# Softmax on 128 folded key columns, feed-forward tiles of up to four blocks, layer 1 divided at block 10

### What is the reference?

```python
for l in range(DEPTH):                       # 2 layers, D_MODEL 1024, D_FF 2816
    x = x + 0.5 * swiglu(rms_norm(x, ffn1_norm[l]), ...)
    z = rms_norm(x, mix_norm[l]) @ w_in[l]   # q, k, v | u, v of a gate | pool input
    y_attn = sliding_window_attention(q, k, v, attn_sinks[l])
    ...                                      # y_gmlp, y_pool
    x = x + concat(y_attn, y_gmlp, y_pool) @ w_out[l]
    x = x + 0.5 * swiglu(rms_norm(x, ffn2_norm[l]), ...)
return rms_norm(x, final_norm)

def sliding_window_attention(q, k, v, sinks):     # BLOCK = WINDOW = 128, 8 heads
    ...                                           # kb, vb: previous and own block, 256 keys
    rel = qi + BLOCK - kj                         # query position - key position
    band = (rel >= 0) & (rel < WINDOW)            # 128 of the 256 keys for each query
    ...
    m = jnp.maximum(jnp.max(scores, axis=-1, keepdims=True), sink)
    p = jnp.exp(scores - m)
    p = p / (jnp.sum(p, axis=-1, keepdims=True) + jnp.exp(sink - m))
```

### What was edited?

For each unit, the valid columns of the two key blocks are laid over each other: where a key of the previous block is valid it replaces the score of the own block, which is not valid there. Maximum, exponential, scaling and transpose then work on 128 columns for each head, and after the transpose two multiplications on GpSimd with 0/1 masks make the two key blocks again. Feed-forward tiles take up to four blocks (512 columns); norms and mixer keep three. Layer 1 is divided at block 10 instead of 9. The first feed-forward of layer 1 starts with three weight chunks per tile (`lead`), as that of layer 0 did with four. The last quarter's tail tiles become (10,13), (13,15), (15,17), (17,18).

```diff
-SPLIT = 9
+SPLITS = [9, 10]
...
-        Pm = sb("Pm", [128, 2, 512], BF16)
+        Pm = sb("Pm", [128, 2, 256], BF16)
...
-        stm = sb("stm", [128, 2, MXT], F32)
+        stm = sb("stm", [128, 2, 512], F32)
...
-        def ffn(fid, hb0, b0, b1, mode, tail=None):
-            tl = split_tiles(b0, b1)
+        def ffn(fid, hb0, b0, b1, mode, tail=None, lead=0):
+            tl = split_tiles(b0, b1, 4)
...
-                if fid == 0 and hb0 == 0 and c0 == 0:
-                    j0 = NWS
+                if lead and c0 == 0:
+                    j0 = lead
                     ws = [load_gu(j) for j in range(j0)]
...
-                P.add("dve", [lambda e: e.tensor_tensor(out=S3(), in0=S3(), in1=mk.unsqueeze(1).broadcast_to([128, 2, 256]), op=ALU.add)],
-                      t_dve(512), rd=[rmk], wr=[s])
-                P.add("dve", [lambda e: e.tensor_reduce(out=sv(0), in_=S3(), axis=AX.X, op=ALU.max, negate=True)],
-                      t_dve(512), rd=[s], wr=[sm])
+                P.add("dve", [lambda e: e.copy_predicated(out=half(1), mask=wide(0).bitcast(mybir.dt.uint16), data=half(0))],
+                      t_dve(256), rd=[rmk], wr=[s])
+                if b == OWNB:
+                    P.add("dve", [lambda e: e.tensor_tensor(out=half(1), in0=half(1), in1=wide(128), op=ALU.add)],
+                          t_dve(256), rd=[rmk], wr=[s])
+                P.add("dve", [lambda e: e.tensor_reduce(out=sv(0), in_=half(1), axis=AX.X, op=ALU.max, negate=True)],
+                      t_dve(256), rd=[s], wr=[sm])
...
-                P.add("sp", [lambda e: e.dma_start_transpose(out=PTs[:, pt.i, :, :], in_=Pm[:, pm.i, :])], 1.2,
+                P.add("sp", [lambda e: e.dma_start_transpose(out=PTs[:, pt.i, 2:4, :], in_=Pm[:, pm.i, :])], 0.8,
                       rd=[pm], wr=[pt], sem=pm, xpose=True)
+                P.add("pool", [lambda e, kb=kb: e.tensor_tensor(out=PTs[:, pt.i, 2 * kb:2 * kb + 2, :], in0=PTs[:, pt.i, 2:4, :], in1=wide(256 + kb * 128), op=ALU.mult)
+                               for kb in range(2)], 2 * t_pool(256), rd=[rmk], wr=[pt], lag=2.5)
...
-                      t_mm(*[256] * 4), rd=pts + rs(rVP, b - base - 1, b - base), wr=[o], lag=3.0)
+                      t_mm(*[256] * 4), rd=pts + rs(rVP, b - base - 1, b - base), wr=[o], lag=0.5)
...
+            sp = SPLITS[l]
+            fin = l == DEPTH - 1
+            norm_half(l, sp, l * 24, direct=l == 0)
+            ffn(2 * l, l, l, sp, "silu", lead=NWS if l == 0 else 3)
...
+            ffn(2 * l + 1, sp, sp, NB, "silu", tail=[(10, 13), (13, 15), (15, 17), (17, 18)] if fin else None)
```

More of the change, by code:

```diff
@@ L475, in tv @@
             return ap.rearrange("p (b t) -> p b t", t=128)
-        tiles0 = split_tiles(0, SPLIT) + split_tiles(SPLIT, NB)
+        tiles0 = split_tiles(0, SPLITS[0]) + split_tiles(SPLITS[0], NB)
         loads = []
@@ L810, in unit @@
             def unit(b, ty, gi, pt):
-                mk = masks[:, 256:512] if b == OWNB else masks[:, 0:256]
                 q0, q1 = (b - ob0) * 128, (b - ob0 + 1) * 128
@@ L814, in unit, with half, wide @@
                 s, E, pm, sm = pG.new(), pE.new(), pPm.new(), psm.new()
-                def S3():
-                    return gb(s).rearrange("p (i k) -> p i k", i=2)
+                def half(kb):
+                    return gb(s).rearrange("p (i k) -> p i k", i=2)[:, :, kb * 128:(kb + 1) * 128]
                 def sv(a, n=2):
                     return smb[:, sm.i, a:a + n]
+                def wide(a0):
+                    return masks[:, a0:a0 + 128].unsqueeze(1).broadcast_to([128, 2, 128])
                 sc = l * 8 + gi * 4 + ty * 2
@@ L833, in unit @@
                       0.1, rd=[rcb], wr=[sm])
-                P.add("act", [lambda e, i=i: e.activation(out=Eb[:, E.i, i, :], in_=gb(s)[:, i * 256:(i + 1) * 256], func=AF.Exp,
+                P.add("act", [lambda e, i=i: e.activation(out=Eb[:, E.i, i, 0:128], in_=half(1)[:, i, :], func=AF.Exp,
                                                           bias=sv(2 + i, 1), scale=1.0, accum_out=sv(6 + i, 1)) for i in range(2)]
                       + [lambda e: e.activation(out=sv(8), in_=sv(4), func=AF.Exp)],
-                      2 * (t_act(256, 1) + 0.1) + 0.25, rd=[s], wr=[E, sm], func="exp")
+                      2 * (t_act(128, 1) + 0.1) + 0.25, rd=[s], wr=[E, sm], func="exp")
                 P.add("dve", [lambda e: e.tensor_tensor(out=sv(10), in0=sv(6), in1=sv(8), op=ALU.add)], 0.1, wr=[sm])
                 P.add("dve", [lambda e: e.reciprocal(out=sv(12), in_=sv(10))], 0.18, wr=[sm])
[L840 to L843, removed]
-                P.add("sp", [lambda e: e.dma_start_transpose(out=PTs[:, pt.i, :, :], in_=Pm[:, pm.i, :])], 1.2,
+                P.add("pool", [lambda e: e.tensor_tensor(out=Pm[:, pm.i, :].rearrange("p (i j) -> p i j", i=2), in0=Eb[:, E.i, :, 0:128],
+                                                         in1=sv(12).unsqueeze(2).broadcast_to([128, 2, 128]), op=ALU.mult)],
+                      t_pool(256), rd=[E, sm], wr=[pm])
+                P.add("sp", [lambda e: e.dma_start_transpose(out=PTs[:, pt.i, 2:4, :], in_=Pm[:, pm.i, :])], 0.8,
                       rd=[pm], wr=[pt], sem=pm, xpose=True)
+                P.add("pool", [lambda e, kb=kb: e.tensor_tensor(out=PTs[:, pt.i, 2 * kb:2 * kb + 2, :], in0=PTs[:, pt.i, 2:4, :], in1=wide(256 + kb * 128), op=ALU.mult)
+                               for kb in range(2)], 2 * t_pool(256), rd=[rmk], wr=[pt], lag=2.5)
             def pv(b, gi, pts, o):
@@ L890, in mixer @@
             if not first:
-                src = SPLIT - 1 - l
+                src = SPLITS[l] - 1 - l
                 P.add("pool", [lambda e: e.tensor_copy(out=KP[:, 0, 0:128], in_=KP[:, 0, src * 128:(src + 1) * 128]),
@@ L965, in build_program @@
         for l in range(DEPTH):
-            norm_half(l, SPLIT, l * 24, direct=l == 0)
-            ffn(2 * l, 0, l, SPLIT, "silu")
+            sp = SPLITS[l]
+            fin = l == DEPTH - 1
+            norm_half(l, sp, l * 24, direct=l == 0)
+            ffn(2 * l, l, l, sp, "silu", lead=NWS if l == 0 else 3)
             consts_layer(l)
[L969 to L978, removed]
+            norm_half(sp, NB, l * 24, lag=0.0 if l else 6.0)
+            ffn(2 * l, sp, sp, NB, "tanh")
+            mixer(l, l, sp, l + 1, l, True)
+            norm_half(l + 1, sp, l * 24 + 16)
+            ffn(2 * l + 1, l + 1, l + 1, sp, "tanh")
+            mixer(l, sp, NB, sp, sp - 1, False)
+            norm_half(sp, NB, l * 24 + 16)
+            if fin:
+                final(split_tiles(OWNB, sp))
+            ffn(2 * l + 1, sp, sp, NB, "silu", tail=[(10, 13), (13, 15), (15, 17), (17, 18)] if fin else None)
         P.schedule()
@@ L1068, in _prep_core @@
     qi = np.arange(128)[:, None]
[L1069 to L1075, removed]
+    kj = np.arange(128)[None, :]
+    later = kj > qi
+    first = np.where(later, MASKV, 0.0) if part == 0 else np.zeros((128, 128))
+    masks = np.concatenate([later, first, qi > kj, qi <= kj], axis=1).astype(f)
     wins = np.array([2, 4, 8, 16], dtype=f)
```

### Where does the old version spend its time?

One profiled execution on the slowest core, in us unless ns is written; L12 is line 12 of the kernel. 1 busy time (PEld: TensorE's weight loads), 2 busy tenths in 40 slices (PEclk: granted clock), 3 DMA queues, 4 the chain that ended last, 5 costly groups with the idle time before them and its releaser, 6 DMA issues.

```text
span 2414.2 us, 48466 instructions; the slowest of 8 cores (2401.7 to 2414.2 us)
## 1 busy us (share of the span) xinstructions
PE 2341.3 (97%) x15664; PEld 1510.2 (63%) x15664; DVE 1450.2 (60%) x3083; ACT 809.1 (34%) x1827; POOL 652.1 (27%) x798
## 2 busy tenths in 40 slices
PE   6999999999999999999999999999999999989997
PEld 3566666655667666666666666766666776656664
DVE  5633456977656985733354337488656589573335
ACT  4311245433255443411131114643215644241114
POOL 1300223433224443300131113243313344340001
PEclk9999999999999999999999999999999999999999
DMA  8544335554435674444444444556444566354443
GB/s 214 94 71 66 66 64 88 78 79 81 70 58 97 99 100 65 76 68 69 66 76 76 73 72 70 82 84 98 74 64 70 87 103 106 55 127 69 68 68 99
DMA packets 145397, 198.75 MB, mean 82 GB/s; under 512 B 78080, under 2 KB 112000, under 8 KB 144512
## 3 DMA queue, kind: packets, MB, share of 16 engines
q0 software_dynamic: 66640, 159.93, 42.1%
q1 hardware_dynamic: 78512, 35.73, 7.2%
HBM read 329.83 MB, written 8.39 MB: 140 GB/s over the span
## 4 chain that ended last, share of the span: by engine, by line
PE 88%; DMA 3%; issue 3%; DVE 2%; POOL 2%; ACT 2%; SPq 0%; DVEq 0%; POOLq 0%; ACTq 0%
PE PS L469 88%; DMA s_PTs<-s_Pm 2%; POOL s_accb L550 1%; ACT s_sqb L527 1%; DMA s_X<-xT 0%; DVE PS L560 0%; POOL s_Pm L840 0%; DVE s_H L570 0%; POOL s_sqb L553 0%; POOL s_accb L546 0%; ACT s_Eb L834 0%; ACT PS L558 0%; DVE s_aT L611 0%; ACT L558 0%; DVE s_stm L608 0%
## 5 line engine op out<-in xcount | busy, mean ns | idle before, releaser
L469 PE MATMUL PS<-s_H,s_FW 128*128 128x384 bf16 (+1 forms) x8448 | 1340.8, 318 | 14.1 <-DVE s_H L570 7.9
L469 PEld LDWEIGHTS PS<-s_H,s_FW 128*128 128x128 bf16 x8448 | 825.0, 98 | 483.5 <-issue 27.5
L469 PE MATMUL PS<-s_aT,s_FW 128*128 128x384 bf16 (+1 forms) x4264 | 674.3, 316 | 12.0 <-DVE s_X L624 6.1
L469 PEld LDWEIGHTS PS<-s_aT,s_FW 128*128 128x128 bf16 x4264 | 413.2, 98 | 247.8 <-issue 22.0
L611 DVE TENSOR_TENSOR s_aT<-s_stm,PS 128x384 bf16<-128x384 f32 x528 | 278.9, 529 | 470.9 <-PE PS L469 459.6
L624 DVE SCALAR_TENSOR_TENSOR s_X<-PS,s_X 128x384 f32<-128x384 f32 (+1 forms) x776 | 402.1, 528 | 158.2 <-PE PS L469 154.7
L603 ACT ACTIVATE s_stm<-PS 128x384 f32<-128x384 f32 (+1 forms) x264 | 127.0, 482 | 701.5 <-PE PS L469 698.7
L469 PE MATMUL PS<-s_H,s_MW 128*128 128x384 bf16 (+2 forms) x1632 | 253.7, 313 | 0.0
L640 POOL DMA_DIRECT2D s_FW<-wdn x128 | 93.6, 731 | 573.3 <-PE PS L469 551.2
L632 POOL DMA_DIRECT2D s_FW<-wgu x176 | 98.7, 561 | 493.3 <-PE PS L469 456.5
L606 ACT ACTIVATE s_stm<-PS 128x384 f32<-128x384 f32 (+1 forms) x264 | 121.9, 464 | 290.6 <-PE PS L469 260.6
(11 more groups left out here) (74 smaller groups left out, 1147.5 us busy)
## 6 DMA issues: line engine op xcount, KB each, us to landing
s_FW<-wgu POOLq DMA_DIRECT2D x176, 512.0 KB, 5.9
s_FW<-wdn POOLq DMA_DIRECT2D x64, 384.0 KB, 5.4
s_FW<-wdn POOLq DMA_DIRECT2D x64, 320.0 KB, 4.6
s_MW<-win POOLq DMA_DIRECT2D x24, 512.0 KB, 5.6
s_MW<-wout POOLq DMA_DIRECT2D x16, 512.0 KB, 5.7
s_X<-xT SPq DMA_DIRECT2D x5, 1536.0 KB, 19.3
out<-s_X SPq DMA_DIRECT2D x6, 768.0 KB, 3.7
out<-s_X SPq DMA_DIRECT2D x6, 512.0 KB, 5.1
```

The source lines that it names most:

```text
L469: return lambda e: e.matmul(out(), lhsT=lhsT(), rhs=rhs(), start=start, stop=stop)
```

### How fast was the old version?

| | |
|---|---|
| median of 3 runs | 2410.71 us (2408.41 to 2413.52) |
| profiled execution | 2415.76 us, span 2414.2 us on its slowest core |
| TensorE matmul busy | 2341.3 us, 97% |
| VectorE, ScalarE, GpSimd busy | 1450.2, 809.1, 652.1 us |
| mask addition, 512 columns (L826) | 132 times 692 ns |
| maximum, 512 columns (L828) | 132 times 682 ns |
| exponential, 256 columns (L834) | 264 times 472 ns |
| scaling on GpSimd, 512 columns (L840) | 132 times 1038 ns |
| granted TensorE clock | 0.9 or more of 2.4 GHz in all 40 slices, 0.995 over the core's span |

### What was expected?

The prediction took TensorE to bound the kernel, busy 2341.3 of 2414.2 us. It booked only 44 us saved on feed-forward matmuls, with the other terms at nothing or cancelling: 2411 - 44 = 2367 us, range 2345 to 2394.

### Did it help?

Run time went down by 0.93%.

The changed kernel took 2393.93 us (median of seven runs), the kernel before 2412.95 us beside it: ratio 0.9907, 95% interval 0.9891 to 0.9923. The change is worth 22 us by the ratio and 19 us by the medians, where 44 us were forecast.

What follows compares the result with a forecast made beforehand.

Steps and rivals of the forecast that it cites:

- TensorE as the bound: Whole kernel: TensorE bounds it, busy 2341.3 of 2414.2 us, with the granted clock at 2.4 GHz in every slice.
- Tiles of up to 512 columns: Feed-forward products: replaced matmuls take 960 us, the 4144 of 512 columns 916 us at 221 ns each; 44 us saved.
- The early start: Start of layer 1 with three weights: may return some of 7.9 us spent waiting for normalised blocks; cancelled, nothing booked.
- the later start of tiles that need two norm tiles: Feed-forward tiles of four blocks: they need two norm tiles before starting; taken to cancel the early start's gain.
- The softmax: Attention: less work on VectorE and ScalarE, more on GpSimd; TensorE waits only 5.2 us for transposes, so nothing booked.
- The forecast's risk: GpSimd, waiting for transposes before masking, loses twice 48.2 us more, passed to TensorE through late weights: 2463 us; slower 0.05.

### Why the prediction went the right way with the wrong size

The measured cause. The kernel got faster by 0.93% (22 us by the ratio) because tiles of four blocks and a division of layer 1 at block 10 with an early start took waits, and a little work, off TensorE, while the order that the scheduler made from the shorter estimates of the softmax on folded columns (the fold) gave part of it back. In the two profiles TensorE's matmuls at their own prices take 5.5 us less and its waiting 18.3 us less. On the kernel before, division and early start together measured 13 us. Tiles of four on top of these brought 18 us without the fold and 27 us with it. The fold then cost 8 us with tiles of four and 18 us with tiles of three. The parts depend on each other and don't simply add up.

That the forecast had the direction right is in good part luck: the one saving that it booked is nearly absent, and the gain came from waits for which it had booked nothing.

TensorE as the bound: right. It was busy 97% of the span before and 98% after, and every gain was a change of its busy or its idle time.

Tiles of up to 512 columns, 44 us booked on matmul time: mis-sized. The count was right: 4144 matmuls of 384 and 2072 of 256 columns became 4144 of 512. The price was read from the busy time of each shape, 169 and 125 ns, and 221 ns was estimated from these for 512 columns. The busy time of a shape counts the tail of a pipelined matmul in full wherever another shape follows: in a stretch of 180 us that TensorE filled, the shapes' busy times add up to 195.0 us, and over the whole span to 2497.6 us where TensorE itself was busy 2341.3 us. From one start to the next a matmul takes 162.5, 109.1 and 215.8 ns at 384, 256 and 512 columns: 0.423, 0.426 and 0.421 ns a column. Nearly nothing is lost on a small tile, and the replaced work went from 899.5 to 894.3 us. The term was 5 us instead of 44 us.

The Trainium skill, "TensorE: Matmul & The Clock Gate", section "Wait — 56ns, not 53.3ns?", gives N/2.4 GHz and about 2.5 ns from start to start at the full clock; worked out from it, my estimate is 162.5, 109.2 and 215.8 ns at these sizes. The traces agree within 0.1 ns. The Trainium skill, "Perfetto Trace Analysis", section "Identifying the Most-Contended Engine", says that matmul busy time is not a good measure of how close a kernel is to its roofline, because matmuls are pipelined and look smaller in the trace. Here they look larger than their turn (326 against 162.5 ns), and the busy time misled about a price, not about the roofline.

What tiles of four brought beyond these 5 us: not foreseen. With the tiles at three blocks in the changed kernel TensorE's busy time was 12.1 us longer and its idle time 11.6 us longer. From start to start 5.2 us of the difference is the matmuls' own time and 20.3 us is waiting, part of it too short to show as idle. Among the waits are those for VectorE to empty PSUM (7.0 and 5.3 us against 2.5 and 1.2 us). That larger tiles give VectorE more time per buffer is the likely reading, but it was not tried alone.

The early start, which was to return some of 7.9 us of waits for normalised blocks, and the later start of tiles that need two norm tiles were let cancel at nothing, and the division at 10 was not priced at all: wrong. Of the 7.9 us, 5.9 us lie in the first 100 us, in layer 0, where a start in layer 1 cannot reach them. The division closes the 9.5 us gap at the last feed-forward: with the division back at 9 the idle time there was 8.5 us again. The likely reason is that the last mixer has a block less and the feed-forward beside it a block more. It opens one of 9.4 us where layer 1 begins, because that group now holds a block which layer 0 finishes last; so alone it measured 4 us, within its uncertainty. The early start closes that one too, and the pair measured 13 us. It also makes three of layer 1's four groups multiples of four blocks: with the division back at 9 the whole change was worth nothing that can be measured (ratio 0.9993).

The softmax, booked at nothing because TensorE waited only 5.2 us for its transposes: wrong, and on the side that the forecast named as its risk, though not by its mechanism. The forecast's risk was GpSimd's waiting for transposes before the new multiplications, passed on to TensorE through late weights. TensorE's only waits for weights in the changed kernel, 5.1 us, lie in the first 100 us, long before the first transpose. With the multiplications left out the ratio was the same, 0.9907. That kernel in the order made from the estimates of before took 2372.58 us instead of 2388.40 us (the gain of the gate's norm was in bf16 there, which left its instruction at 479 ns), and TensorE's idle time beside the mixers fell from 19.1 to 8.0 us. In the complete kernel, where no instruction differed but the order, the estimates of before gave 2382.20 us instead of 2393.93 us, 6 us by the ratio. So the order costs about 6 of the 8 us that the fold lost there. What the multiplications cost beside it is not shown. The shorter estimates let the scheduler place the units closer, while the transposes' landing fell only from 4.3 to 3.5 us (median) when their size was halved: units then meet in the transposes, and GpSimd waited 66.8 us for them in the kernel without multiplications, 32.5 us in the better order. That the close placing works through the transposes is my reading of these waits; that the order costs the time is shown.

### What carries over to other kernels?

The busy time of a group of pipelined matmuls is no price: take the time from one start to the next, at each size, before a saving is booked on shape. When a scheduler orders tasks by estimates, a change of one stage's estimates reorders all engines, and that can cost more than the shorter instructions bring; try the new instructions in the old order too. Look whether a change of a division puts a late block into an early group, and give the engine other work until it is there.

### What was not expected of the hardware?

Halving a transpose from 512 to 256 columns hardly shortened it: its time on the issuing queue went from 1176 to 1154 ns, its shortest landing from 2.4 to 2.3 us, and its median landing from 4.3 to 3.5 us. In one and the same order of TensorE's work the halved ones landed no sooner (median 4.3 us against 4.0 us). A matmul costs nearly the same per column at 256, 384 and 512 columns (0.426, 0.423 and 0.421 ns), with a weight load of 98 ns for each. By the profile, in which GpSimd's spans are rough, its multiplication of 256 bf16 columns from SBUF took 670 ns, longer than its scaling of 256 columns from f32 to bf16 (613 ns).
